# Four banks in turn for the last out products, and two pairs of banks for the row tiles of the last norm

### What does this kernel compute?

```python
def conv_ffn(x, buf, w_in, conv_w, w_out):
    h = x @ w_in
    gate, up = h[..., :D_FF], h[..., D_FF:]
    gate, buf_new = causal_dwconv(gate, conv_w, buf)
    return (jax.nn.silu(gate) * up) @ w_out, buf_new
...
        y, ffb = conv_ffn(x, ff_buf[i], w_ff_in[i], ffconv_w[i], w_ff_out[i])
        ffs.append(ffb)
        x = layer_norm(ALPHA * x + y, ln_ff_g[i], ln_ff_b[i])
```

### What was edited?

In the last layer the groups use banks 0 to 3 in turn instead of 0 to 5, so a group waits for the addition of the group four before it. Even rows 0 to 6 are turned into banks 4 and 5, odd rows 1 to 7 into banks 6 and 7, and the turn of a row waits for the scaling of the row two before; rows 8 and 9 use banks 0 to 3. Six rows are turned between groups, after groups 16, 18, 21, 24, 26 and 29. On VectorE the gain and bias of a row (`row_affine`) now stand ahead of the next row's statistics while groups run, and after the groups between the next row's statistics and its shift. The other layer block keeps six banks.

```diff
--- before.py
+++ after.py
@@ -1255,6 +1255,7 @@
     TAIL += [(q, o, (NCH - 2, NCH - 1)) for q in (1, 2) for o in range(KD)]
     DONE = SPL * KD * (NCH - 2)
     NT = len(TAIL)
+    RING = BANKS if odd else 4
 
     def tail_index(r, j):
         return (1 + r - SPL) * KD + j
@@ -1263,9 +1264,11 @@
             ((q * NS, P), (q * NS + P, P), (q * NS + 2 * P, NS - 2 * P if q < 2 else SEQ - 2 * NS - 2 * P))]
     ROWS.append((SPL - 1, S0, DEC))
 
+    TURN = [2 * KD, 2 * KD + 2, 2 * KD + 5, 3 * KD, 3 * KD + 2, 3 * KD + 5]
+
     def row_banks(n):
 
-        return 6 if n <= 6 else 2 * (n - 7)
+        return 4 + 2 * (n % 2) if n <= 7 else 2 * (n - 8)
 
     with ExitStack() as mem:
         mem.callback(s.close)
@@ -1622,11 +1625,11 @@
                     pe.wait_ge(s("h_lo"), CT * (cs[0] + 1))
                 if i < SPL:
                     pe.wait_ge(s("free0"), SPL * (FT - 1) + i + 1)
-                elif i < 2 * SPL:
+                elif i < min(RING, 2 * SPL):
                     pe.wait_ge(s("free1"), SPL * (FT - 2) + i + 1)
                 else:
-                    pe.wait_ge(s("out_free"), DONE + i - BANKS + 1)
-                group(m.ps[:, i % BANKS, 0:NS], q, o, cs)
+                    pe.wait_ge(s("out_free"), DONE + i - RING + 1)
+                group(m.ps[:, i % RING, 0:NS], q, o, cs)
 
             def odd_product(i, q):
 
@@ -1682,9 +1685,12 @@
                 if n == 0:
 
                     pe.wait_ge(s("st_rows"), 1)
-                pe.wait_ge(s("out_free"), DONE + (NT if n > 6 else KD * (q + 2)))
-                if 1 <= n <= 6:
-                    pe.wait_ge(s("row_scaled"), n)
+                pe.wait_ge(s("out_free"), DONE + (NT if n > 7 else KD * (q + 2)))
+                if n == 0:
+
+                    pe.wait_ge(s("free1"), SPL * FT)
+                if 2 <= n <= 7:
+                    pe.wait_ge(s("row_scaled"), n - 1)
                 for k in range(KD):
                     ins = pe.transpose(m.ps[0:k0, row_banks(n) + k // 4, (k % 4) * P:(k % 4 + 1) * P],
                                        m.z[:, k, c:c + k0], m.ident[:, :])
@@ -1702,8 +1708,8 @@
                 else:
                     if i == KD:
                         turn_state()
-                    if i >= 2 * KD + 1 and (i - 2 * KD - 1) % 3 == 0:
-                        turn_rows((i - 2 * KD - 1) // 3)
+                    if i in TURN:
+                        turn_rows(TURN.index(i))
 
             if odd:
                 odd_product(0, 0)
@@ -1745,7 +1751,7 @@
                                        m.ident[:, :])
                 ins.then_inc(s("ost_turned"), 1)
             else:
-                for n in range(5, len(ROWS)):
+                for n in range(len(TURN), len(ROWS)):
                     turn_rows(n)
 
         @block.scalar
@@ -1912,7 +1918,7 @@
                 if KD <= i < 2 * KD:
 
                     dve.wait_ge(s("out_free"), DONE + i - KD + 1)
-                dve.tensor_tensor(m.z[:, o, SPLIT[q]], m.ps[:, i % BANKS, 0:NS], m.z[:, o, SPLIT[q]], ALU.add)\
+                dve.tensor_tensor(m.z[:, o, SPLIT[q]], m.ps[:, i % RING, 0:NS], m.z[:, o, SPLIT[q]], ALU.add)\
                    .then_inc(s("out_free"), 1)
                 if odd and cs[-1] == NCH - 1 and o >= 1:
                     accumulate(SPL + q, o)
@@ -2091,14 +2097,13 @@
                 else:
                     if i == KD + 1:
                         state_rows()
-                    if i >= 2 * KD + 2:
-                        n, k = divmod(i - 2 * KD - 2, 3)
-                        if k == 0:
+                    for n, at0 in enumerate(TURN):
+                        if i == at0 + 1:
+                            if n >= 1:
+                                row_affine(n - 1)
                             row_stats(n)
-                        if k == 1:
+                        if i == at0 + 2:
                             row_shift(n)
-                        if k == 2:
-                            row_affine(n)
             if odd:
                 square_sums(4)
                 centre(5)
@@ -2188,13 +2193,11 @@
                     ins = dve.tensor_copy(ostrow[:, k, :], m.ps[0:3 * KT, 6 + k, 0:P])
                 ins.then_inc(s("ost_rows"), 1)
             else:
-                DONE_ROWS = (NT - 1 - 2 * KD - 2) // 3
-                for n in range(DONE_ROWS, len(ROWS) + 1):
-                    if n < len(ROWS) and n > DONE_ROWS:
-                        row_stats(n)
-                        row_shift(n)
-                    if n > DONE_ROWS:
-                        row_affine(n - 1)
+                for n in range(len(TURN), len(ROWS)):
+                    row_stats(n)
+                    row_affine(n - 1)
+                    row_shift(n)
+                row_affine(len(ROWS) - 1)
 
 
 
```

### Where does the old version spend its time?

One profiled execution on the slowest core, in us unless ns is written; L12 is line 12 of the kernel. 1 busy time (PEld: TensorE's weight loads), 2 busy tenths in 40 slices (PEclk: granted clock), 3 DMA queues, 4 the chain that ended last, 5 costly groups with the idle time before them and its releaser, 6 DMA issues. The chain is left out here.

```text
span 3141.1 us, 52954 instructions
## 1 busy us (share of the span) xinstructions
PE 3009.7 (96%) x22592; PEld 2885.3 (92%) x22592; DVE 1595.7 (51%) x2718; ACT 722.8 (23%) x1413; POOL 1089.4 (35%) x731
## 2 busy tenths in 40 slices
PE   8999999999999999999999969996999999999995
PEld 7999668999999999999999958885999999999995
DVE  2338665744444334478666645563473344433456
ACT  2213473310110100123221235553121001101012
POOL 2233101253222332327532147774452322322330
PEclk9999999999999999999999989997999999999998
DMA  6120102011111111114323134321311111111111
GB/s 173 45 62 7 48 1 85 14 54 45 43 41 41 48 54 48 41 28 126 98 84 97 59 104 110 89 69 54 94 39 41 54 48 41 43 46 41 48 41 57
DMA packets 265152, 185.48 MB, mean 59 GB/s; under 512 B 49833, under 2 KB 249879, under 8 KB 264919
## 3 DMA queue, kind: packets, MB, share of 16 engines
q1 hardware_dynamic: 264919, 182.11, 19.7%
HBM read 148.24 MB, written 33.84 MB: 58 GB/s over the span
## 5 line engine op out<-in xcount | busy, mean ns | idle before, releaser
L148 PE MATMUL ps<-xhi,whi 128*128 128x364 f32 (+1 forms) x3504 | 1159.7, 331 | 18.8 <-POOL wlo L1417 15.0
L149 PE MATMUL ps<-xlo,whi 128*128 128x364 f32 (+1 forms) x3504 | 1154.6, 330 | 0.0
L154 PE MATMUL ps<-xhi,wlo 128*128 128x364 f32 (+1 forms) x3504 | 1153.6, 329 | 0.0
L148 PEld LDWEIGHTS ps<-xhi,whi 128*128 128x128 f32 (+1 forms) x3504 | 659.1, 188 | 24.1 <-POOL wlo L1417 16.6
L149 PEld LDWEIGHTS ps<-xlo,whi 128*128 128x128 f32 (+1 forms) x3504 | 659.5, 188 | 3.2 <-issue 0.3
L154 PEld LDWEIGHTS ps<-xhi,wlo 128*128 128x128 f32 (+1 forms) x3504 | 658.8, 188 | 1.4
L1414 POOL TENSOR_SCALAR whi<-wraw 128x1024 fp32r<-128x1024 f32 x168 | 189.7, 1129 | 1235.6 <-PE ps L154 1235.3
L1980 DVE TENSOR_TENSOR z<-ps,z 128x364 f32<-128x364 f32 x432 | 232.0, 537 | 575.2 <-PE ps L154 575.2
L1417 POOL TENSOR_TENSOR wlo<-wraw,whi 128x1024 fp32r<-128x1024 f32 x168 | 431.6, 2569 | 14.0
L148 PE MATMUL ps<-eo_hhi,whi 128*128 128x364 f32 x528 | 174.5, 331 | 0.0
L148 PE MATMUL ps<-oo_hhi,whi 128*128 128x364 f32 x528 | 174.2, 330 | 0.0
(11 more groups left out here) (405 smaller groups left out, 4408.3 us busy)
## 6 DMA issues: line engine op xcount, KB each, us to landing
wraw<-in_w_ff_in SPq DMA_DIRECT2D x88, 512.0 KB, 3.7
wraw<-in_w_ff_out SPq DMA_DIRECT2D x44, 512.0 KB, 3.4
qkvz<-eo_ob SPq DMA_DIRECT2D x32, 546.0 KB, 4.6
wraw<-in_w_in_o SPq DMA_DIRECT2D x32, 512.0 KB, 4.5
z<-residual SPq DMA_DIRECT2D x6, 1456.0 KB, 8.2
wraw<-in_w_in_e SPq DMA_DIRECT2D x17, 512.0 KB, 3.9
residual<-z SPq DMA_DIRECT2D x3, 1456.0 KB, 6.7
dn_gb<-gates SPq DMA_DIRECT2D x34, 128.0 KB, 3.4
```

The costliest lines, as they stand in the source:

```text
L148: one = pe.matmul(out, whi, xhi, start=start, stop=False)
L149: two = pe.matmul(out, whi, xlo, start=False, stop=False)
L154: return pe.matmul(out, wlo, xhi, start=False, stop=stop)
```

### How fast was the old version?

| | |
|---|---|
| time, median of 3 runs | 3146.82 us (3145.96 to 3149.22) |
| the profiled execution's own time | 3142.87 us |
| its span | 3141.1 us |
| TensorE matmul busy | 3009.7 us (96%) |
| VectorE busy | 1595.7 us (51%) |
| ScalarE busy | 722.8 us (23%) |
| window 3100 to 3108 us: TensorE, VectorE, ScalarE busy | 4.75, 4.54, 1.95 us |
| window 3124 to 3132 us: TensorE, VectorE, ScalarE busy | 0.00, 6.78, 3.83 us |

### What was predicted before the run?

TensorE bounds the groups, then a TensorE-VectorE-ScalarE chain, and VectorE in steady state. Last addition 3106.9, turn 1.1, rows 16.0, scaling 1.7, gain and bias 2.5 give 3128.2 to 3129 against 3134.0: 5.3 us saved, 3141.5 us (3138.8 to 3144.8).

### What happened to the run time?

New time over old: 0.9978, so close to no change.

The changed kernel took 3142.58 us (median of 18 runs), the kernel before 3149.91 us in the same set: ratio 0.9978, 95% interval 0.9971 to 0.9986. Timed again in a second set, the changed kernel took 3144.68 us against 3149.34 us: ratio 0.9986, interval 0.9978 to 0.9995. The profiled spans say nothing of this (3140.8 us after, 3141.1 us before): the kernel before was profiled in an execution of 3142.87 us, quicker than all its 18 timed ones (3145.96 to 3153.38 us). That execution began its tail at 3049.65 us and that of the changed kernel at 3054.41 us, 4.76 us later, and the instructions ahead of that point are the same. So the traces are compared over one stretch: from the start of the first addition of group 0 to the end of the last gain and bias.

A forecast was written before the change was run, and what follows sets the result against it.

The forecast's parts named there:

- Four waits of 0.5 us between groups vanish, about 2 us.: At turns between groups, four waits of about 0.5 us for the scaling of the row before vanish, about 2 us.
- Rows 5 and 6 are no longer done one after the other.: After the last addition, alternating pairs end the one-pair sequence of rows 5 and 6, with TensorE waits of 2.46 and 4.01 us.
- Behind the last group, gain and bias of a row now stand between the next row's statistics and its shift.: On VectorE the order hides the 0.60 us root wait, 4.0 us a row for 4.6; row 9's 1.44 us scaling lies bare.
- The turn of row 3 stalls 1.2 us for an addition behind row work.: On TensorE, row 3's turn waits 1.2 us for group 23's addition, behind 4 us of row work on VectorE.
- The sixth turn: Inside the groups, turning a sixth row adds 0.9 us.
- The last addition ends near 3106.9 us on the clock of the trace before, the rest at 3128.2 to 3129.: Row work ahead delays the last addition to about 3106.9 us; the last gain and bias ends at 3128.2 to 3129, against 3134.0.
- the turn behind the last addition: After the last addition, a turn takes 1.1 us before the remaining rows.
- The four rows: Behind the last addition, four rows at 4.0 us each on VectorE take 16.0 us.
- One row fewer is left behind the last addition.: After the last addition one row fewer remains; a row costs VectorE 4.0 us in the new order, about 4.6 before.
- The rival: Additions held back by row work starve the four banks, stalling 2 us at rows 3 to 6; ends at 3149 us; slower: 0.04.
- Faster by over 0.2%: Outcome for the whole kernel's time, given a chance of 0.32.
- within 0.2%: Outcome for the whole kernel's time, given a chance of 0.64.

### Why was the prediction right?

The forecast was a time 5.3 us shorter, 3141.5 us in a range of 3138.8 to 3144.8. The measured time was 3142.58 us. That the time itself came so near is in part luck. The forecast was counted from 3146.82 us, the median of three runs of the kernel before; over 18 runs that median is 3149.91 us, and 5.3 us less than this is 3144.6 us, near the upper end of the range. In the second set the changed kernel took 3144.68 us, 4.7 us less than the kernel before. The size of the saving is better judged by the trace. The part of the trace that the change touches, from the first addition of the last 32 groups to the last gain and bias, fell from 84.37 to 79.29 us, by 5.08 us.

**The main cause is the second pair of PSUM banks for the row tiles.** With the pairs alone, and the turns and VectorE's order left as they were, this stretch took 77.68 us, 6.7 us less than before and 1.6 us less than with the whole change, and the time was 0.9978 of that before (0.9969 to 0.9987), the same ratio as with the whole change. The 1.6 us are read from the traces; the times do not show them. With everything changed except that one pair of banks was left, the stretch took 103.32 us and the ratio was 1.0055: without the second pair the new turns and orders make the kernel slower. The four-bank ring of the groups, which frees the second pair, left the stretch at 84.35 us by itself. The Trainium skill, page "PSUM — Partial Sum Buffer", section "PSUM bank collisions raise a hardware error", asks that PSUM be guarded by semaphores, in the simple version bank by bank, since two engines must not touch one bank in the same group of 32 partitions at once. The traces agree as to the order of work: with one pair TensorE waits until ScalarE's read is over, and with two it does so at no turn between the groups. No run here lets two engines collide.

Point by point:

- *Four waits of 0.5 us between groups vanish, about 2 us.* The mechanism was right, the term too small. With the pairs alone the last addition came 2.70 us earlier, 0.7 us a turn. A turn that has to wait also loses its overlap with the matmul before it. In the kernel before, the one turn without a wait starts 0.16 us after the start of the matmul ahead (3068.38 and 3068.54 us), and one with a wait of 0.51 us starts 0.85 us after it (3075.24 and 3076.09). The additions on the two sides show the same: 2.87 us apart (3068.74 and 3071.61) against 3.57 (3075.61 and 3079.18). So a wait of 0.5 us costs 0.7.
- *Rows 5 and 6 are no longer done one after the other.* Right. TensorE waited 2.46 and 4.01 us for ScalarE at these two turns. With the pairs alone, row 5 was turned with no wait, rows 6 and 7 still waited 1.59 and 1.36 us, and what follows the last addition fell from 30.28 to 26.29 us.
- *Behind the last group, gain and bias of a row now stand between the next row's statistics and its shift. This hides the 0.60 us wait for the root, 4.0 us a row for 4.6, and bares the scaling of the last row.* Right in kind and nearly in size: 4.12 us a row and 1.55 us bare. With the old order put back behind the groups the stretch grew by only 0.53 us.
- *The turn of row 3 stalls 1.2 us for an addition behind row work.* It did, for 0.88 us. The sixth turn was put at 0.9 us; additions with a turn between them start 2.87 us apart where they start 2.00 us apart without one, which is 0.87 us.
- *The last addition ends near 3106.9 us on the clock of the trace before, the rest at 3128.2 to 3129.* The last addition started at 3110.86 us and took 0.48; less the 4.76 us by which this trace ran late ahead of the tail, it ended at 3106.6. In the same way the last gain and bias ended at 3133.70 - 4.76 = 3128.9 us. The terms as written add up to 3128.2 us. One between these two was too small: the turn behind the last addition was put at 1.1 us, and the first statistics started 2.06 us after that addition ended (3111.34 and 3113.40 us). TensorE had stood idle for 3.68 us, and from 3111.40 to 3113.40 us its granted clock was 0.50; a turn at full clock, row 5's in the kernel before, had its statistics start 1.09 us after it (3106.16 and 3107.25 us). The four rows took 16.3 us for 16.0. The last addition, 0.3 us early, and the spare 0.8 us in the upper end of the forecast covered it.
- *One row fewer is left behind the last addition.* True, and in the sum a row of 4 us counted as work moved out of the end. But its price cancels it: with five rows between the groups instead of six, everything else as changed, the stretch was 79.12 us against 79.29. The sum had this price in it (the turn, the stall, the late addition) but did not set it against the row, and so did not say that the rest of the change returns 1.6 us of what the banks give: 1.44 us by the new orders on VectorE, and 0.17 by the sixth row.

The rival, a slower result from additions that starve the four banks, did not happen: no group waited for a bank, with the ring alone or with the whole change. Faster by over 0.2% had the chance 0.32 and within 0.2% had 0.64. The first set read 0.22% less, which is the less likely of the two, and the second 0.14%; both intervals hold 0.2%, and 5.1 us of 3149 are 0.16%.

### What carries over to other kernels?

When a turn, a statistic and a scaling pass a PSUM tile from TensorE to VectorE to ScalarE, give the tile a second buffer first, and take the banks from a ring whose rows show no waits. Moving more such work in between the matmul groups is a different matter: where VectorE also frees the banks and adds the results, work put ahead of the last addition delays everything behind it. Price each part of a change apart, for here the banks gave 6.7 us and the new turns and orders took 1.6 us back, nearly all of it by the orders. And where a change touches only the end of a long kernel, compare the stretch itself in both traces; here the work ahead of it moved by 4.8 us between two executions, as much as the whole effect.

### What had not been expected of the hardware

Waits of TensorE cost more than their length. In the kernel with one pair of banks the engine stood idle 2.51 us, and the matmuls behind it then started every 0.30 us for about 3 us, where they start every 0.17 us otherwise; from 3076.1 to 3079.4 us the granted clock was 0.50, the window holding the three groups had a mean of 0.80, and behind an idle time of 4.85 us the mean was 0.69. These are stretches at the lower of the two levels, 1.2 GHz, ahead of the return to 2.4 GHz. The Trainium skill, page "TensorE: Matmul & The Clock Gate", section "Wait — 56ns, not 53.3ns?", gives the start-to-start time in the slow state as the columns divided by 1.2 GHz; an estimate from this page for 364 columns is 303 ns, and the trace agrees with 0.30 us. The length of a wait did not decide alone: behind one of 2.88 us the clock stayed at 1.00. Behind the 0.5 us waits of the kernel before, and the 0.88 us one of the changed kernel, groups still took 2.0 us. In all 8.2 us of what a single pair added up to the end of the last group, 22.88 us against the whole change, were slower matmuls rather than waits. Both kernels also turned rows at the lower clock behind the groups: the one before after 4.01 us of idle time, the changed one after 3.68 us, with a granted clock of 0.50 in the first 2 us of each.
